# Sample tile in two column groups, gate tokens in parts of 384, 384 and 320, bisection steps two units later

## The diff under test

A helper gives the sample's tile as two groups: token rows go to PSUM partitions 0 to 63 with the first half of the output columns, and to 64 to 127 with the second half. In the gate a part is three tiles, and the third part is two tiles and the sample's. The bisection steps 18 to 31 and the choice at their end stand two units later. In the output projection the sample's tile is projected whole, before the turn of tile 7.

```diff
+def column_groups(i, n):
+    if i < NT:
+        return [(slice(0, P), slice(0, n))]
+    return [(slice(c * NS, (c + 1) * NS), slice(c * (n // 2), (c + 1) * (n // 2))) for c in range(2)]
...
 # gate
-    parts = [(b, t) for b in range(PAIRS) for t in (0, 4, NT)]
+    parts = [(b, t) for b in range(PAIRS) for t in (0, 3, 6)]
-        width = lambda t: NS if t == NT else 512
+        width = lambda t: 3 * P if t < 6 else TOK - 6 * P
...
+                tiles = min(3, NT - t)
+                dst = A["mixT"][:, t * D:(t + tiles) * D].rearrange("p (i k t) -> p i k t", i=tiles, k=KD)[:, :, PAIRS + b, :]
+                ins = nc.scalar.activation(dst, ps[q % 2][:, :tiles * P].rearrange("p (i t) -> p i t", i=tiles), ACT.Silu)
+                if t + 3 > NT:
+                    ins = nc.scalar.activation(A["ret"](NT)[:, b, :], ps[q % 2][:, tiles * P:tiles * P + NS], ACT.Silu)
+                ins.then_inc(z_taken, 1)
...
 # mixers (index_projection likewise, with N_QI for W)
-    halving_in.update({SECOND + n - 2 * TILES: (n,) for n in range(2 * TILES, BISECT)})
-    CHOOSE = SECOND + BISECT - 2 * TILES
+    halving_in.update({SECOND + 2 + n - 2 * TILES: (n,) for n in range(2 * TILES, BISECT)})
+    CHOOSE = SECOND + 2 + BISECT - 2 * TILES
...
-                    mm = nc.tensor.matmul(psZ[u % 2][:rows_of(i), :], A["uT"][:, k, cols_of(i)], w[:, c, k, :],
-                                          start=(k == 0), stop=(k == KD - 1))
+                    for rows, of in column_groups(i, W):
+                        mm = nc.tensor.matmul(psZ[u % 2][rows, :of.stop - of.start], A["uT"][:, k, cols_of(i)], w[:, c, k, of],
+                                              start=(k == 0), stop=(k == KD - 1), tile_position=(0, rows.start), skip_group_check=True)
...
-                    nc.scalar.activation(dst, psZ[u % 2][:n, :], ACT.Copy).then_inc(z_taken, 1)
+                    for rows, of in column_groups(i, W):
+                        ins = nc.scalar.activation(dst[:, of], psZ[u % 2][rows, :of.stop - of.start], ACT.Copy)
+                    ins.then_inc(z_taken, 1)
...
 # output_projection
+            def project_sample():
+                for k in range(KD):
+                    for rows, of in column_groups(NT, D):
+                        mm = nc.tensor.matmul(ps[rows, NT % 2, of], A["mix"](NT)[:, k, :], w[:, k, of], start=(k == 0), stop=(k == KD - 1),
+                                              tile_position=(0, rows.start), skip_group_check=True)
+                mm.then_inc(y_ready, 1)
...
-                project_half(i, 0)
-                if i:
+                if i == NT:
+                    project_sample()
                     turn(i - 1)
-                project_half(i, 1)
+                else:
+                    project_half(i, 0)
+                    if i:
+                        turn(i - 1)
+                    project_half(i, 1)
...
-                nc.vector.tensor_tensor(h[:n, i % 2, :], ps[:n, i % 2, :], x[:n, i % 2, :], ALU.add).then_inc(h_ready, 1)
+                for rows, of in column_groups(i, D):
+                    ins = nc.vector.tensor_tensor(h[:n, i % 2, of], ps[rows, i % 2, of], x[:n, i % 2, of], ALU.add)
+                ins.then_inc(h_ready, 1)
```

More of the change, by code:

```diff
@@ L292, in _ @@
             for i in range(TILES):
-                n = rows_of(i)
                 if i >= 3:
@@ L296, in _ @@
                 for k in range(KD):
-                    mm = nc.tensor.matmul(psZ[i % 3][:n, :N_QI], A["uT"][:, k, cols_of(i)], w[:, k, :], start=(k == 0), stop=(k == KD - 1))
+                    for rows, of in column_groups(i, N_QI):
+                        mm = nc.tensor.matmul(psZ[i % 3][rows, :of.stop - of.start], A["uT"][:, k, cols_of(i)], w[:, k, of],
+                                              start=(k == 0), stop=(k == KD - 1), tile_position=(0, rows.start), skip_group_check=True)
                 mm.then_inc(z_ready, 1)
@@ L314, in _ @@
                     act.wait_ge(nat_ready, i - 2)
-                nc.scalar.activation(z[:n, i % 3, :N_QI], psZ[i % 3][:n, :N_QI], ACT.Copy).then_inc(z_taken, 1)
+                for rows, of in column_groups(i, N_QI):
+                    ins = nc.scalar.activation(z[:n, i % 3, of], psZ[i % 3][rows, :of.stop - of.start], ACT.Copy)
+                ins.then_inc(z_taken, 1)
                 if i:
@@ L586, in take @@
                         act.wait_ge(rotated[c], p)
-                    nc.scalar.activation(z[c][:n, :], psZ[u % 2][:n, :], ACT.Copy).then_inc(z_taken, 1)
+                    for rows, of in column_groups(i, W):
+                        ins = nc.scalar.activation(z[c][:n, of], psZ[u % 2][rows, :of.stop - of.start], ACT.Copy)
+                    ins.then_inc(z_taken, 1)
                 else:
@@ L597, in take @@
                             act.wait_ge(k_stored, 16 * q)
-                    nc.scalar.activation(z[c][:n, :], psZ[u % 2][:n, :], ACT.Copy)
-                    nc.scalar.activation(nat[:n, c, :], psZ[u % 2][:n, :], ACT.Square).then_inc(z_taken, 1)
+                    for rows, of in column_groups(i, W):
+                        nc.scalar.activation(z[c][:n, of], psZ[u % 2][rows, :of.stop - of.start], ACT.Copy)
+                        ins = nc.scalar.activation(nat[:n, c, of], psZ[u % 2][rows, :of.stop - of.start], ACT.Square)
+                    ins.then_inc(z_taken, 1)
             def take_turned(kind, q):
```

## The program it belongs to

```python
z = u @ w_in                                   # (tokens, 1024) @ (1024, 3908), float32
qa, ka, va, qi, ki, wi, qr, kr, vr, gr = jnp.split(z, splits, axis=-1)
...
idx = _index_topk(qi, wi, ki, pos, 256)        # the kernel finds the 256th score by bisection
...
ret = jax.nn.silu(gr) * on                     # gate
mix = jnp.concatenate([att, ret], axis=-1)
h = x + mix @ w_out                            # output projection, then RMSNorm, router, experts
```

## The kernel as it stood

| | before |
|---|---|
| time, median of 3 | 1625.03 us (1623.83 to 1631.98) |
| profiled execution: time, span | 1623.91 us, 1622.0 us |
| busy over the span: PE, PEld, DVE, ACT | 1401.2, 706.9, 753.4, 495.2 us |
| gate, 62 to 112 us: PE, ACT; granted clock | 49.67, 4.66 us; 0.94 |
| index projection, 115 to 160 us: PE, DVE, ACT; clock | 44.15, 4.56, 7.62 us; 0.96 |
| first pass, 255 to 500 us: PE, DVE, ACT; clock | 239.86, 170.52, 108.72 us; 0.98 |
| second pass, 500 to 700 us: PE, DVE, ACT; clock | 195.75, 161.80, 106.61 us; 0.99 |

### Profiler output for the unedited kernel

How to read it: one execution, slowest core, us unless ns; L and a number is a source line. 1 busy time by engine, 2 the same in 40 slices (tenths; PEclk the granted TensorE clock), 3 DMA queues, 4 the chain that set the end, 5 groups by cost and what they waited for, 6 DMA issues and landing times. The chain is left out here.

```text
span 1622.0 us, 23056 instructions
## 1 busy us (share of the span) xinstructions
PE 1401.2 (86%) x8715; PEld 706.9 (44%) x8715; DVE 753.4 (46%) x1908; ACT 495.2 (31%) x932; POOL 164.8 (10%) x210
## 2 busy tenths in 40 slices
PE   3999887999999999989995999889990599999970
PEld 3446422545454444436653676535540233333320
DVE  5001823687868977847775666412225111111115
ACT  3101522445455775226663333200000011111110
POOL 0001100000000000000003333000003200100005
PEclk7899858999999999999997999999995799999995
DMA  7470513000104000030004999768320499999978
GB/s 210 101 281 7 174 37 78 1 1 1 26 1 156 23 13 26 27 130 1 1 2 121 418 418 417 303 250 302 126 72 1 134 389 422 423 421 422 423 285 330
DMA packets 88025, 282.76 MB, mean 174 GB/s; under 512 B 35768, under 2 KB 37464, under 8 KB 67288
## 3 DMA queue, kind: packets, MB, share of 16 engines
q1 hardware_dynamic: 63312, 162.00, 27.4%
q0 software_dynamic: 21168, 107.01, 17.1%
q10 hardware_dynamic: 3456, 12.58, 1.9%
HBM read 240.03 MB, written 46.65 MB: 177 GB/s over the span
## 5 line engine op out<-in xcount | busy, mean ns | idle before, releaser
L456 PE MATMUL x_psZ<-w,uT 128*128 128x512 f32 (+1 forms) x864 | 385.0, 601 | 6.3 <-PEq L65 6.3
L456 PEld LDWEIGHTS x_psZ<-w,uT 128*128 128x128 f32 (+1 forms) x864 | 157.5, 187 | 204.7 <-issue 203.7
L1959 PE MATMUL e_psG<-e_wgu,e_xT 128*32 128x512 f32 x1536 | 171.6, 599 | 7.2 <-DMA e_wgu<-in_w_up 5.6
L1573 PE MATMUL o_ps<-o_w,k_mixT 128*128 128x512 f32 (+1 forms) x288 | 128.9, 601 | 6.8 <-DMA o_w<-in_w_out 6.8
L2024 DVE TENSOR_TENSOR e_h<-e_gate,e_psG 128x256 f32<-128x256 f32 x24 | 14.7, 612 | 248.5 <-ACT e_gate L1991 248.5
L1076 DVE TENSOR_SCALAR_CACHE_REDUCE x_junk<-sc,x_mid 128x384 bf16<-128x384 f32 (+3 forms) x128 | 109.2, 909 | 1.1
L1959 PEld LDWEIGHTS e_psG<-e_wgu,e_xT 128*32 128x32 f32 x1536 | 48.8, 111 | 112.9 <-issue 112.9
L1944 PE MATMUL e_psY<-e_wd,e_hT 128*32 128x512 f32 x768 | 87.4, 595 | 1.8 <-ACT e_hT L1997 1.8
L1573 PEld LDWEIGHTS o_ps<-o_w,k_mixT 128*128 128x128 f32 (+1 forms) x288 | 52.3, 187 | 71.3 <-issue 62.2
L1332 PE MATMUL s_psK<-k_identity,s_ring 128*128 128x128 f32 x512 | 65.7, 284 | 16.2 <-DMA s_ring<-in_cache_k,k_quarter_id 16.0
L1059 ACT ACTIVATE mask_s<-sc_s,x_nmid 64x2112 bf16<-64x2112 f32 x32 | 65.7, 2052 | 22.0 <-DVE x_nmid L1072 21.9
(11 more groups left out here) (324 smaller groups left out, 1977.0 us busy)
## 6 DMA issues: line engine op xcount, KB each, us to landing
e_wgu<-in_w_gate SPq DMA_DIRECT2D x32, 1024.0 KB, 13.0
e_wgu<-in_w_up SPq DMA_DIRECT2D x32, 1024.0 KB, 15.2
e_wd<-in_w_down SPq DMA_DIRECT2D x32, 1024.0 KB, 13.0
w<-in_w_in SPq DMA_DIRECT2D x6, 2048.0 KB, 9.6
y_rows<-e_y ACTq DMA_DIRECT2D x24, 512.0 KB, 8.0
y_rows<-sc SPq DMA_DIRECT2D x18, 512.0 KB
skew<-bias_rows SPq DMA_DIRECT2D x8, 576.0 KB
n_x<-in_x_prompt SPq DMA_DIRECT2D x8, 512.0 KB, 4.4
```

The lines of the kernel that those rows point to most:

```text
L456: mm = nc.tensor.matmul(psZ[u % 2][:rows_of(i), :], A["uT"][:, k, cols_of(i)], w[:, c, k, :], start=(k == 0), stop=(k == KD - 1))
L1573: mm = nc.tensor.matmul(ps[:n, i % 2, half * 512:(half + 1) * 512], A["mix"](i)[:, k, :], w[:, k, half * 512:(half + 1) * 512], start=(k = ...
L1959: mm = nc.tensor.matmul(psG[strip(s), v, :].rearrange("p (c f) -> p c f", c=2), xT[:, v, k, strip(s)], wgu[:, slot_of(v, s), :, k, :], sta ...
```

## A guess before measuring

The prediction took TensorE as last to finish in the four changed places; 19 - 3 + 2 + 4 + 5.5 = 27.5 us saved gave 1597.5 us, between 1591 and 1608.

## Measured

Faster: a run takes 1.1% less time than it did.

| | before | after |
|---|---|---|
| time, median | 1624.94 us (4 runs) | 1608.21 us (4 runs, 1605.85 to 1612.16) |
| ratio to before, 95% interval | | 0.989 (0.9866 to 0.9914) |
| profiled execution: time, span | 1623.91, 1622.0 us | 1607.86, 1606.0 us |

Faster by 1.1%, 16.7 us by the medians, where 27.5 were forecast. The forecast was 1597.5 us, between 1591 and 1608: the median is 0.2 us above that range, and the ratio times the 1625.03 us of before is 1607.2.

The account below looks back on a forecast made before the run.

Parts of the forecast that it names:

- TensorE bounds the projections, and a pair takes 0.22 to 0.27 us: Projection passes: TensorE finishes last; a pair at 256 columns takes 0.22 to 0.27 us, a sample unit 3.5 to 4.3.
- 3 us are taken back for waits at the starts of the passes, where evictions no longer hide behind long units: First turns of each pass: waits for evictions and rotations, each eviction now two instructions; 3 us off the gain.
- The steps moved two units later relieve the second pass: Start of the second projection pass: the two bisection steps that move later relieve it; no separate size given.
- The gate gives 4 us: Gate: 64 instructions of 64 columns cost 7.6 us; at the long rate their columns are worth 3.5, so 4 saved.
- The index projection gives 2 us: Index projection: its last tile, 4.58 us, gives about 2 us.
- The output projection gives 5.5 us: Output projection: the last sum follows the turn of the tile before and its 1.23 us product, giving 5.5 us.
- The expert stage simply starts earlier, and the other stages that the change does not touch keep their time: Behind the output projection: the expert stage should simply start earlier; the forecast's sum has no term for untouched stages.
- the mixers' term: Both projection passes: six shorter sample units give 17 to 21 us, say 19, less 3 us for waits.

## Looking back

### Why the forecast of faster held, and why the gain came out at 16.7 us and not 27.5

The main cause of the gain: two matmuls of 64 stationary columns each (a pair) run at the same time on the two halves of TensorE's columns. A unit of the sample's tile (one of its six projections) fell from 7.08 to 3.67 us. With both halves put on the same columns, and as many instructions as the changed kernel has, a unit took 7.12 us and the kernel 1.0005 of its time before (0.9985 to 1.0024): without the overlap nothing is left of the gain. The Trainium skill says under "TensorEngine Tiling (Array Packing)", section "Key Properties", that tiles operate independently and may run in parallel; these two runs agree, 3.67 against 7.12 us.

Point by point:

- *TensorE bounds the projections, and a pair takes 0.22 to 0.27 us.* Right in the two passes, with 0.229 us a pair, but not in the gate (below). Six units should have given 6 x 3.41 = 20.5 us.
- *3 us are taken back for waits at the starts of the passes, where evictions no longer hide behind long units.* Too little, and the first of two mis-sized terms. The mixers became 14.4 us shorter (468.1 to 453.7), so 6 were lost. In the first pass 8.8 of 10.2 us arrived, in the second 5.7. In the second ScalarE still ran two bisection steps when the short units began; TensorE waited 3.39 us for turned keys behind them, and then worked at a granted clock of 0.50. With one of those steps moved away the wait was gone and the mixers took 448.1 us. The forecast had weighed the steps that stand in the short units, not those of the unit before. The Trainium skill says under "TensorEngine Tiling (Array Packing)", section "PSUM Bottleneck", that tiling speeds up TensorE but not the emptying of PSUM. Here the evictions are short (0.36 us each); what held TensorE up was their place in ScalarE's order, behind the steps.
- *The steps moved two units later relieve the second pass.* Right in one profile: with them put back TensorE waited another 3.16 us and the mixers took 6.7 us more. In the time of the whole kernel it could not be told apart (0.9889 of before, where the changed kernel took 0.989 and 0.9881 in its two series), so what the move is worth stays open. It cleared the short units, not the unit before them, where the wait of 3.39 us came from.
- *The gate gives 4 us.* The second mis-sized term, and a step that failed: it took TensorE's end for the stage's end. TensorE did finish 5.2 us earlier, but the next stage started only 1.7 us earlier, because 18 transfers of zero rows were still under way. They had set the stage's end before the change too: TensorE was done at 111.66 us, the DMA engines still moved 94 GB/s from 112 to 114, and the next stage started at 115.28. With those transfers moved into the next stage, the pause between the stages fell from 7.11 to 1.28 us and the kernel took 1599.04 us, 0.9815 of before. With the transfers in place, five profiles with the new gate show 72.8 to 74.3 us for the stage, against 74.9 in the one profile before; so it is not shown that shorter TensorE work gave anything here. The answer that gave TensorE's 49.67 of 50 us in the gate also gave a DMA share of 0.90, which should have been read.
- *The index projection gives 2 us.* Its last tile did (4.58 to 2.42 us), but the stage gave 0.9: after the longer pause its first two tiles ran 1.0 us longer, at the lower clock.
- *The output projection gives 5.5 us.* Right: 5.7 us by the stage. The last sum follows the turn of the tile before and its product, as forecast.
- *The expert stage simply starts earlier, and the other stages that the change does not touch keep their time (taken for granted).* The last stages, the experts among them, did start earlier at nearly their old length (395.8 against 395.2 us). But index scores and attentions took 1.4 and 4.8 us more in the profiled execution. In the attentions this went with the granted clock: 0.90 over the sample's attention, against 0.95 before. The two attentions took 342.6 us in this profile and 337.8 before; a repeat of the same program came to 340.8, and a kernel with the column groups, one bisection step and the zero rows moved to 338.2, with a clock of 0.96 in the sample's. So the loss varies from one execution to the next and does not follow from the column groups; whether they make it likelier, the single profile of before cannot show. The Trainium skill says under "TensorE: Matmul & The Clock Gate", section "Part 1: The HAM clock gate (the "warmup" mystery)", that the number of slow matmuls at a kernel's start varies from run to run; the two profiles of one kernel show the like at the end of an attention. In the index scores VectorE waited 1.60 us for the last of 32 small transfers of wi. Such a wait, of 1.1 to 2.0 us, stands in all seven profiles of the changed kernel and its variants and not in the one of before; why these transfers land later stays open.

The forecast's sum of 27.5 us and the 16.0 us between the two profiles differ by 1.6 in the mixers, 2.4 in the gate, 1.1 in the index projection, and some 6.8 in stages that were taken to stay as they were, less 0.2 in the output projection and 0.2 of rounding. That the mixers' term came so near, 16 us forecast and 14.4 measured, is partly luck: the forecast had put the six units at 19 us where 20.5 were possible, and the loss at 3 where it was 6. With one bisection step and the zero rows both moved, the same column groups brought the kernel to 1591.48 us, 0.9786 of before.

### What to carry to other kernels

A tile that fills half of the stationary columns costs as much as a full one (7.08 against 7.03 to 7.13 us a unit here); splitting its output columns over two column groups about halved its time on TensorE (3.67 us), with twice the instructions. Before counting the gain, list for each stage what ends just before or just behind TensorE (transfers awaited at the barrier, another engine's queue), because the stage can end with that afterwards, as the gate did with its transfers. Work with slack behind a long unit is in the way behind a short one, also when it was put into the unit before.

### What the runs showed of the hardware

- Two groups of 64 columns and 256 moving columns lose little: 0.229 us a pair against 0.221, half of the 0.443 us that one instruction of 512 columns took. At 128 moving columns, in the prompt's value product, a pair had lost up to 0.046 us (0.157 against 0.111).
- A wait of TensorE of 3.39 us was followed by a stretch at a granted clock of 0.50: scores of 2.08 us in place of 1.16, and a unit of 5.74 in place of 3.67. So the wait cost about 6.4 us in this execution; with one bisection step moved away the mixers took 5.5 us less. In three other profiles the same wait (3.40 us) was followed by a unit of 4.18 to 4.30 us.
- The clock after the same short waits came back at different moments in two executions of one program (value products of 1.93 us at a granted clock of 0.50 against 1.08 us at 1.00).
